# Expert blocks without a tail: no transposes of tail rows, and the activations' transposes behind the gathered rows'

## The chip, the cores and the metric

One core of one Trainium2 chip. The metric is the device time of one execution in microseconds (us), the median of several runs; smaller is better. The engines are named as in the profile: PE is TensorE (PEld its weight loads), DVE VectorE, ACT ScalarE, POOL GpSimd, SP SyncE. SP does nothing but issue the large transfers.

## The reference, cut to what matters

A trunk of one layer over 512 tokens of width 1024: a mixer (gated convolution and a recurrent scan), then a mixture of experts, then a norm. The change touches the mixture of experts only:

```
t      = RMSNorm(x)                       # 512 tokens x 1024
top 4 of 32 experts for each token, gates = softmax of the four
gu     = t[rows of e] @ w_gu[e] + b_gu[e] # 1024 -> 2048
act    = (clip(up) + 1) * (min(gate, 7) * sigmoid(1.702 * min(gate, 7)))
y      = act @ w_down[e] + b_down[e]      # 1024 -> 1024
x[row] += gate * y
```

All values are float32. An expert's weights are 12 MB, so the 32 experts have some 400 MB to be read once.

## The kernel before, in words

The mixer and the routing take the first third of the run. Then come 32 expert blocks, one for each expert. A block has 96 slots for tokens: a head of 64 and a tail of 32. `tail_of(n)` reads a flag that says whether block n has over 64 tokens. PE, DVE, ACT and POOL each read it on their own queue and branch on it (`of_tail`), so that a block without a tail skips most of the tail's work. The flags stand 32 words into `ints`, and block 32, which doesn't exist, reads as one without a tail.

**The data of a block.** Each slot's row is fetched as two half rows of 512 numbers by an indirect transfer of POOL: 128 partitions for the head (`xg_a`) and 64 for the tail (`xg_b`). PE turns them round by transposes in `transpose_x`: four of 128x128 into bank 5 and four of 64x64 into bank 6. DVE multiplies them with the norm's gain out of the banks into `xi_a` and `xi_b` (`x_ready`). `gate_up` multiplies them with the 8 pieces of `w_gu` (1 MB each) and adds the bias, DVE and ACT make the activations, `transpose_act` turns these round into bank 3 (head) and bank 4 (tail), ACT copies them to SBUF (`act_transposed`, semaphore `s_ate`), and `down` multiplies them with the 4 pieces of `w_down`.

**The order on PE.** One loop holds two steps. Step i does, in this order: the products that pick the slots' values of block i+3's rows (`slot_values`), `gate_up` of block i+1, then `down_block` of block i: `transpose_act(i)`, `transpose_x(i+2)`, the head's bias product, a wait for ACT's copy (`s_ate`), in a tailed block the tail's bias product, and the product with `w_down`. Steps 0 to 30 run so; step 0 stands before the loop, and the loop's body holds an odd step and then an even one. Block 31's `down_block` stands behind the loop, without a `transpose_x`.

**The other queues.** DVE's step i: the rows of block i+2 (`slot_rows`), the one-hot tables of block i+3, the activations of block i+1 (`swiglu`, which waits for `gate_up(i+1)` and for `transpose_act(i)`), `x_ready(i+2)`, then `finish_y(i)`. ACT's step: the copy of the transposed activations of block i, the sigmoid of block i+1, and y of block i. POOL: `gather(i+2)` (waits for the rows of block i+2 and for `transpose_x(i+1)`), then `scatter(i)`, which adds y to the sum in HBM. SP: each piece of weights is asked for as soon as PE has used the piece that lay in its place, in the fixed order up pieces 0 to 7, down pieces 0 to 3. There is one place for each up piece and two for each down piece.

Lines that the prediction speaks of: L1755 `slot_values`; L1767 and L1769 `transpose_x`, head and tail; L1782 and L1789 the products with `w_gu`, head and tail; L1796 and L1800 their bias; L1806 and L1809 `transpose_act`, head and tail; L1819 and L1825 the bias of the down product, head and tail; L1832 and L1840 the product with `w_down`, head and tail; L771 and L774 ACT's copy, head and tail; L790 y; L536 the gathers; L540 the additions to the sum; L1260 the copy in `finish_y`.

Of the kernel before, what the change touches and what calls it, by code (L numbers as in the profile page):

```python
# [11 lines left out]
P = 128  # L12
# [9 lines left out]
E = 32  # L22
# [3 lines left out]
HB = 32  # L26
SLOTS = HA + HB
UP_ROWS = 1
# [15 lines left out]
M_ID, M_HEAD, M_TRI, M_ONE, M_PACK, M_SPREAD, M_N = 0, 1, 2, 3, 4, 8, 12  # L44
# [10 lines left out]
def build(nc, x, w_in, pcol, consts, masks, iota, wa_up, g_up, w_out, w_router, b_router,  # L55
# [4 lines left out]
    with ctx:  # L60
# [11 lines left out]
        mats = sb("tables", [P, M_N, P])  # L72
# [5 lines left out]
        def bank(b, lo=0, hi=512):  # L78
            return psum[:, b * 512 + lo:b * 512 + hi]

        ident = mats[:, M_ID, :]
# [49 lines left out]
        xg_a, xg_b = area[:, 21248:21760], area[0:2 * HB, 21760:22272]  # L131
        xi_a = area[:, 22272:22784].rearrange("p (k s) -> p k s", k=KD)
        xi_b = area[:, 22784:23040].rearrange("p (k s) -> p k s", k=KD)
# [70 lines left out]
        u_ready, t_ready, x_ready = ([sem(f"{n}_ready{c}") for c in range(2)] for n in ("U", "T", "X"))  # L204
# [635 lines left out]
        def _(dve):  # L840
# [354 lines left out]
            def slot_rows(n, col):  # L1195

                dve.wait_ge(s_idx, n + 1)
                if not first(n):
                    dve.wait_ge(s_gath, 32 * n)
                nc.vector.tensor_copy(picked[:, :, 0:6], bank(6, 256, 268).rearrange("p (m v) -> p m v", m=2))  # L1200
                dve.drain()
                rows = row_f[:, :, 0]
                tt(rows, picked[:, :, 2], i_neg, ALU.mult)
                nc.vector.reduce_sum(gate_tab[:, :, col], picked[:, :, 3:6], AX.X)
                dve.drain()
                tt(rows, rows, picked[:, :, 0], ALU.add)
                dve.drain()
                tt(rows, rows, picked[:, :, 1], ALU.add)
                dve.drain()
                tt(row_g[:, :], rows, i_row, ALU.add)  # L1210
                tt(row_tab[:, :, col], rows, i_row, ALU.add)
                dve.drain().then_inc(s_row, 1)  # L1212
# [4 lines left out]
            def gained(dst, b, s):  # L1217
                return tt(dst.rearrange("p (f k) s -> p k f s", f=2),
                          bank(b, 0, 8 * s).rearrange("p (k f s) -> p k f s", f=2, s=s),
                          pc[:, PC_GX:PC_GX + KD].rearrange("p (f k o) -> p k f o", f=2, o=1)  # L1220
                          .to_broadcast((P, 4, 2, s)), ALU.mult)

            def x_ready(n, read):
                dve.wait_ge(s_xt, n + 1)
                if not first(n):
                    dve.wait_ge(s_gu, read)
                gained(xi_a, 5, HA)
                gained(xi_b, 6, HB)
                dve.drain().then_inc(s_xti, 1)

            def bias_of(dst, col, done):
# [50 lines left out]
            for m in range(2, T // SLOTS + 1):  # L1282
                dve.drain()
                stt(nbx, cnt, float(m * SLOTS), nbx, ALU.is_gt, ALU.add)
            x_ready(0, 0)
            slot_rows(1, slice(1, 2))
            select_slots(slice(2, 3))
            dve.drain()
# [27 lines left out]
            ts(ext_m, ext_m, 1.0, float(SLOTS), ALU.subtract, ALU.mult)  # L1316
            dve.drain().then_inc(extra_known, 1)
            of_tail(tail_of(0), lambda tail: swiglu(0, tail))
            x_ready(1, 1)
            bias_of(bsel_g, expert(slice(1, 2)), s_bg)  # L1320

            def step(i):
                slot_rows(i + 2, bass.ds(i + 2, 1))
                select_slots(bass.ds(i + 3, 1))
                if not first(i):
                    dve.wait_ge(s_dn, i)
                bias_of(bsel_d, expert(bass.ds(i, 1)), s_bd)
                of_tail(tail_of(i + 1), lambda tail: swiglu(i + 1, tail))
                x_ready(i + 2, i + 2)
                bias_of(bsel_g, expert(bass.ds(i + 2, 1)), s_bg)  # L1330
                of_tail(tail_of(i), lambda tail: finish_y(i, tail, bass.ds(i, 1)))

# [9 lines left out]
            def extra_block(j):  # L1342
                e, m = ext_e[:, bass.ds(j, 1)], ext_m[:, bass.ds(j, 1)]
                dve.drain()
                ts(extab[1][:, 0, :], i_exp[:, 0:E], e, None, ALU.is_equal)
                dve.drain()
                mask = extab[1][:, 0:1, :].to_broadcast((P, NT, E))
                tt(t_a, rank1[:, :, 0:E], mask, ALU.mult)
                tt(t_b, gate, mask, ALU.mult)
                dve.drain()  # L1350
                nc.vector.reduce_sum(r1, t_a, AX.X)
                nc.vector.reduce_sum(gx, t_b, AX.X)
                dve.drain()
                ts(r1, r1, m, None, ALU.add)
                bf16_parts(lambda p: slotd[:, :, 3 + p], gx, gr, gx)
                dve.drain()
                one_hots(lambda a: r1[:, a:a + 1])
                slot_rows(j + E + 1, slice(XB, XB + 1))
                x_ready(j + E + 1, j + E)
                dve.wait_ge(s_gu, j + E)  # L1360
                bias_of(bsel_g, e[0:3 * E, :], s_bg)
                swiglu(j + E, True)
                dve.wait_ge(s_dn, j + E)
                bias_of(bsel_d, e[0:3 * E, :], s_bd)
                finish_y(j + E, True, slice(XB, XB + 1))
# [17 lines left out]
        def _(pe):  # L1383
# [3 lines left out]
            for a in range(NT):  # L1387
                pe.wait_ge(h_ready, a + 1)
                for k in range(KD):
                    last = nc.tensor.transpose(bank(k, a * P, (a + 1) * P), xa[:, a, k * P:(k + 1) * P], ident)  # L1390
# [40 lines left out]
            for g in range(NG):  # L1431
# [15 lines left out]
                for q in range(g * GQ, (g + 1) * GQ):  # L1447
                    b = fill(("p", q))
                    m0 = (q - g * GQ) * P
                    for k in range(KD):  # L1450
                        last = mm(bank(b), wbuf[g % 4][:, k, m0:m0 + P], hT[:, k, :], start=(k == 0), stop=(k == KD - 1))  # L1451
# [279 lines left out]
            for a in range(NT):  # L1731
                last = nc.tensor.transpose(bank(b, a * E, (a + 1) * E), lgts[:, a * P:(a + 1) * P],
                                           mats[0:E, M_ID, 0:E])
# [6 lines left out]
            def tail_of(n):  # L1740
                return pe.value_load(ints[0:1, bass.ds(n + 32, 1)], min_val=0, max_val=1)
# [17 lines left out]
            def piece(t, k, rows):  # L1759

                return t.rearrange("q (m i r) -> q m i r", i=P, r=rows)[:, k // rows, :, k % rows]

            def transpose_x(n):

                pe.wait_ge(s_gath, 32 * n + 32)
                for k in range(4):
                    nc.tensor.transpose(bank(5, k * P, (k + 1) * P), piece(xg_a, k, UP_ROWS), ident)  # L1767
                for k in range(4):
                    last = nc.tensor.transpose(bank(6, k * 2 * HB, (k + 1) * 2 * HB), piece(xg_b, k, UP_ROWS),  # L1769
                                               mats[0:2 * HB, M_ID, 0:2 * HB])  # L1770
                last.then_inc(s_xt, 1)

            def gate_up(n, tail):
# [71 lines left out]
            def of_tail(tail, what):  # L1845
                with pe.If(tail > 0):
                    what(True)
                with pe.Else():
                    what(False)
# [5 lines left out]
                pe.wait_ge(s_bg, n + 1)  # L1855
                of_tail(tail_flag, lambda tail: gate_up(n, tail))

            def down_block(n, tail, x_after, h, loads):
                pe.wait_ge(s_act, n + 1)
                if not first(n):  # L1860
                    pe.wait_ge(s_fin, n)
                transpose_act(tail)
                if x_after is not None:
                    transpose_x(x_after)
                pe.wait_ge(s_bd, n + 1)
                down(n, tail, h, loads)

# [1 line left out]
            pe.wait_ge(routed, 1)  # L1869
            pe.wait_ge(s_sel, 1)  # L1870
            slot_values()
            transpose_x(0)
            pe.wait_ge(s_xti, 1)
            pe.wait_ge(s_sel, 2)
            pe.wait_ge(s_row, 1)
# [1 line left out]
            pe.wait_ge(s_bg, 1)  # L1877
            of_tail(tail_of(0), lambda tail: gate_up(0, tail))
            pe.wait_ge(s_row, 2)
            transpose_x(1)  # L1880
            def step(i, h):
                this, following = tail_of(i), tail_of(i + 1)
                pe.wait_ge(s_xti, i + 2)
                pe.wait_ge(s_sel, i + 3)
                pe.wait_ge(s_row, i + 2)
                slot_values()
                up_block(i + 1, following)
                pe.wait_ge(s_row, i + 3)
                of_tail(this, lambda tail: down_block(i, tail, i + 2, h, i * 8 + 16 - 8 * h))

            step(0, 0)
            with pe.Fori(1, E - 2, 2) as i:
                step(i, 1)
                step(i + 1, 0)
            of_tail(tail_of(E - 1), lambda tail: down_block(E - 1, tail, None, 1, 8 * E))
            pe.wait_ge(extra_known, 1)
            n_extra = pe.value_load(ints[0:1, EXTRA:EXTRA + 1], min_val=0, max_val=EXTRA - 1)
            with pe.If(n_extra > 0):
                with pe.Fori(0, n_extra) as j:
                    pe.wait_ge(s_sel, j + E + 3)  # L1900
                    pe.wait_ge(s_row, j + E + 1)
                    pe.wait_ge(s_xti, j + E + 1)
                    slot_values()
                    pe.wait_ge(s_row, j + E + 2)
                    transpose_x(j + E + 1)
                    pe.wait_ge(s_xti, j + E + 2)
                    pe.wait_ge(s_free, j + E)
                    pe.wait_ge(s_bg, j + E + 2)
                    gate_up(j + E, True)
                    down_block(j + E, True, None, 0, j * 16 + 8 * E + 16)  # L1910


def tables():
# [81 lines left out]
```

## Time and profile before

| | |
|---|---|
| median of 3 runs | 1542.72 us (1538.22 to 1548.15) |
| the profiled execution | 1542.35 us, its span in the trace 1540.4 us |
| PE busy | 1390.7 us, 90% of the span |
| DVE, ACT, POOL busy | 32%, 13%, 18% |
| mean granted clock of PE | 0.962 of full speed |
| chain that ended last | PE 60%, issue 17%, DMA 15%, DVE 3%, the rest under 2% each |
| bytes | 443.75 MB read from HBM, 16.84 MB written |

The span is the profiled execution from its first to its last record; some 2 us of the device time lie outside it. A PE that is busy for 90% isn't at its peak, since its products overlap and waits shorter than their latency don't show. A transfer's time to landing runs from its issue by the queue to the last packet, so it includes the time it stood behind others.

### The profile page before, as it was taken

The numbers are of one execution on the slowest core, as the hardware profiler recorded it, in microseconds if no ns is written. First come the engines' busy times: TensorE is split into PE (matmuls) and PEld (weight loads), VectorE is DVE, ScalarE is ACT, GpSimd is POOL, SyncE is SP. The second block draws the span as 40 slices with busy tenths as digits, with TensorE's granted clock in tenths as the row PEclk, the third lists the DMA queues.
The fourth block names the chain that finished last, engine by engine and source line by source line (L and its number), as shares of the span: only waits on it lengthen the run. The fifth ranks groups of instructions, "written<-read, shape, count | busy, mean of one in ns | idle before, by whom it ended". The sixth has DMA issues, their size and how long they took to land.

```text
span 1540.4 us, 26576 instructions
## 1 busy us (share of the span) xinstructions
PE 1390.7 (90%) x10000; PEld 549.8 (36%) x10001; DVE 488.6 (32%) x1124; ACT 192.7 (13%) x346; POOL 271.3 (18%) x205
## 2 busy tenths in 40 slices
PE   6999987889756989999999999899989899999993
PEld 3444447775432323332322333232323222322320
DVE  1124546563444223222223222222322222322311
ACT  3003312331110000000010000000000000100012
POOL 0000028531501112111111121121112111111210
PEclk9999999999987999999999999999999999999996
DMA  8221010002567999999999999999999999999913
GB/s 333 77 82 55 28 55 5 4 3 47 207 251 314 366 414 415 408 415 414 415 411 373 393 407 414 413 408 413 416 414 415 411 414 413 415 407 395 391 55 125
DMA packets 75021, 454.79 MB, mean 295 GB/s; under 512 B 12670, under 2 KB 12670, under 8 KB 24048
## 3 DMA queue, kind: packets, MB, share of 16 engines
q1 hardware_dynamic: 63184, 432.90, 68.8%
q0 software_dynamic: 10624, 16.80, 4.6%
q10 hardware_dynamic: 1152, 4.19, 0.7%
q8 instruction: 48, 0.79, 0.2%
q14 instruction: 13, 0.11, 0.0%
HBM read 443.75 MB, written 16.84 MB: 299 GB/s over the span
## 4 chain that ended last, share of the span: by engine, by line
PE 60%; issue 17%; DMA 15%; DVE 3%; POOLq 1%; DVEq 1%; ACT 1%; POOL 1%; ACTq 0%; SPq 0%
PE psum L1782 21%; PE psum L1832 12%; DMA weight_ring<-in_w_gu 12%; PE psum L1789 7%; PE psum L1840 4%; PE psum L1668 3%; DMA work_area<-h_scratch,rows_to_gather 3%; DVE work_area L845 1%; PE psum L1767 1%; PE psum L1493 1%; PE psum L1806 1%; PE psum L1474 1%; PE psum L1504 1%; PE psum L1769 1%; PE psum L1796 1%
## 5 line engine op out<-in xcount | busy, mean ns | idle before, releaser
L1782 PE MATMUL psum<-weight_ring,work_area 128*64 128x512 f32 x2048 | 470.7, 606 | 29.5 <-DMA weight_ring<-in_w_gu 24.4
L1782 PEld LDWEIGHTS psum<-weight_ring,work_area 128*64 128x64 f32 x2048 | 139.6, 138 | 331.3 <-issue 281.5
L540 POOL DMA_INDIRECT sum_scratch<-work_area,rows_to_add x32 | 51.8, 1620 | 837.3 <-DVE tail_sums L853 449.0
L849 DVE TENSOR_SCALAR work_area<-psum 128x512 f32<-128x512 f32 (+1 forms) x48 | 31.6, 686 | 502.1 <-PE psum L1806 258.3
L1451 PE MATMUL psum<-work_area,weight_ring 128*128 128x512 f32 x416 | 183.1, 598 | 5.2 <-issue 2.7
L1789 PE MATMUL psum<-weight_ring,work_area 128*32 128x512 f32 x1024 | 123.1, 598 | 0.0
L1832 PE MATMUL psum<-weight_ring,work_area 128*64 128x512 f32 x512 | 122.9, 618 | 0.0
L1832 PE MATMUL psum<-work_area 128*64 128x512 f32 x512 | 122.1, 614 | 0.0
L1451 PEld LDWEIGHTS psum<-work_area,weight_ring 128*128 128x128 f32 x416 | 78.7, 192 | 108.8 <-issue 108.8
L771 ACT ACTIVATE work_area<-psum 128x512 f32<-128x512 f32 x32 | 19.1, 597 | 625.1 <-PE psum L1806 327.1
L536 POOL DMA_INDIRECT work_area<-h_scratch,rows_to_gather x62 | 64.1, 1033 | 37.5 <-DVEq L1212 18.9
L1832 PEld LDWEIGHTS psum<-weight_ring,work_area 128*64 128x64 f32 x512 | 34.3, 140 | 75.9 <-issue 75.2
L1832 PEld LDWEIGHTS psum<-work_area 128*64 128x64 f32 x512 | 34.2, 140 | 75.9 <-issue 75.4
L790 ACT ACTIVATE work_area<-psum,work_area 128x512 f32<-128x512 f32 x32 | 22.0, 687 | 305.2 <-PE psum L1840 200.9
L853 DVE SCALAR_TENSOR_TENSOR tail_sums<-psum,work_area 64x512 f32<-64x512 f32 x16 | 11.9, 743 | 151.5 <-ACT work_area L792 151.5
L1789 PEld LDWEIGHTS psum<-weight_ring,work_area 128*32 128x32 f32 x1024 | 26.7, 109 | 90.2 <-issue 90.2
L1668 PE MATMUL psum<-weight_ring,work_area 128*128 128x512 f32 x128 | 56.5, 596 | 0.0
L540 POOL DMA_INDIRECT sum_scratch<-tail_sums,rows_to_add x32 | 45.0, 1406 | 9.8 <-issue 9.8
L849 DVE TENSOR_SCALAR work_area<-iota_tables,work_area 128x256 bf16<-128x256 f32 x136 | 43.8, 382 | 0.0
L845 DVE TENSOR_TENSOR work_area<-psum,channel_params 128x512 f32<-128x512 f32 x74 | 38.8, 566 | 14.5 <-PE psum L1769 13.4
L1767 PE MATMUL psum<-tables,work_area 128*128 128x128 f32 x132 | 23.1, 303 | 20.3 <-DMA work_area<-h_scratch,rows_to_gather 20.3
L845 DVE TENSOR_TENSOR work_area<-work_area 128x512 f32<-128x512 f32 (+4 forms) x65 | 40.2, 639 | 3.9
(219 smaller groups left out, 1209.6 us busy)
## 6 DMA issues: line engine op xcount, KB each, us to landing
weight_ring<-in_w_gu SPq DMA_DIRECT2D x256, 1024.0 KB, 21.5
weight_ring<-in_w_down SPq DMA_DIRECT2D x64, 1024.0 KB, 20.6
work_area<-in_w_down SPq DMA_DIRECT2D x64, 1024.0 KB, 20.1
weight_ring<-in_w_in SPq DMA_DIRECT2D x13, 1024.0 KB, 5.0
work_area<-in_x SPq DMA_DIRECT2D x8, 512.0 KB, 5.0
weight_ring<-in_w_out SPq DMA_DIRECT2D x1, 4096.0 KB, 25.3
h_scratch<-work_area ACTq DMA_DIRECT2D x4, 512.0 KB, 7.4
sum_scratch<-work_area ACTq DMA_DIRECT2D x4, 512.0 KB, 9.3
```

The source lines that it names most:

```text
L536: pool.indirect_dma_start(xg, None, src, bass.IndirectOffsetOnAxis(ap=rows, axis=0), bounds_check=2 * T - 1, oob_is_err=False).then_inc(s_ ...
L540: pool.indirect_dma_start(dst, bass.IndirectOffsetOnAxis(ap=rows, axis=0), y, None, bounds_check=2 * T - 1, oob_is_err=False, compute_op=A ...
L790: last = nc.scalar.activation(y_a, bank(7), ACT.Copy, scale=gate_tab[:, 0, col])
L845: return nc.vector.tensor_tensor(out, a, b, op)
L849: return nc.vector.tensor_scalar(out, a, s1, None, op0)
L1451: last = mm(bank(b), wbuf[g % 4][:, k, m0:m0 + P], hT[:, k, :], start=(k == 0), stop=(k == KD - 1))
L1668: last = mm(bank(b), y_tiles[k][:, a * P:(a + 1) * P], wout_sb[:, k, n * 512:(n + 1) * 512], start=(k == 0), stop=(k == KD - 1))
L1767: nc.tensor.transpose(bank(5, k * P, (k + 1) * P), piece(xg_a, k, UP_ROWS), ident)
L1782: last = mm(half(f, c), xi_a[:, k, :], wgu_sb[:, k, c0:c0 + 512], start=(k == 0), stop=False, skip_group_check=True)
L1789: last = mm(quarter(q, 2), xi_b[:, k, :], wgu_sb[:, k, q * 512:(q + 1) * 512], start=(k == 0), stop=False, skip_group_check=True)
L1832: last = mm(half(f, 7), actT_a[:, k, :], wdn[h][:, k, f * 512:(f + 1) * 512], start=False, stop=(k == KD - 1), skip_group_check=True)
L1840: last = mm(quarter(q, 4), actT_b[:, k, :], wdn[h][:, k, f * 512:(f + 1) * 512], start=(k == 1), stop=(k0 == KD - 2), skip_group_check=True)
```

## The change

`transpose_x` and `x_ready` get the flag of the block whose rows they treat. Where it isn't set, the four transposes of tail rows (L1769) and DVE's multiplication of them are left out. The gathers are as before: the tail's rows are fetched all the same. On PE, `transpose_x(i+2)` leaves `down_block` and gets a branch of its own on the flag of block i+2, which stands ahead of the branch of `down_block(i)`. So the transposes of the gathered rows, and their wait for the gather, now come before the wait for the activations and their transposes, and the bias product of `down` follows directly on the transposes of the activations. PE and DVE each read one more flag at the beginning of their step.

```
-            def x_ready(n, read):
+            def x_ready(n, read, tail):
...
                 gained(xi_a, 5, HA)
-                gained(xi_b, 6, HB)
+                if tail:
+                    gained(xi_b, 6, HB)
                 dve.drain().then_inc(s_xti, 1)
...
             def step(i):
+                coming = tail_of(i + 2)
                 slot_rows(i + 2, bass.ds(i + 2, 1))
...
-                x_ready(i + 2, i + 2)
+                of_tail(coming, lambda tail: x_ready(i + 2, i + 2, tail))
...
-            def transpose_x(n):
+            def transpose_x(n, tail):
                 pe.wait_ge(s_gath, 32 * n + 32)
                 for k in range(4):
-                    nc.tensor.transpose(bank(5, k * P, (k + 1) * P), piece(xg_a, k, UP_ROWS), ident)
-                for k in range(4):
-                    last = nc.tensor.transpose(bank(6, ...), piece(xg_b, k, UP_ROWS), ...)
+                    last = nc.tensor.transpose(bank(5, k * P, (k + 1) * P), piece(xg_a, k, UP_ROWS), ident)
+                if tail:
+                    for k in range(4):
+                        last = nc.tensor.transpose(bank(6, ...), piece(xg_b, k, UP_ROWS), ...)
                 last.then_inc(s_xt, 1)
...
-            def down_block(n, tail, x_after, h, loads):
+            def down_block(n, tail, h, loads):
                 pe.wait_ge(s_act, n + 1)
                 if not first(n):
                     pe.wait_ge(s_fin, n)
                 transpose_act(tail)
-                if x_after is not None:
-                    transpose_x(x_after)
                 pe.wait_ge(s_bd, n + 1)
                 down(n, tail, h, loads)
...
             def step(i, h):
-                this, following = tail_of(i), tail_of(i + 1)
+                this, following, coming = tail_of(i), tail_of(i + 1), tail_of(i + 2)
...
                 up_block(i + 1, following)
                 pe.wait_ge(s_row, i + 3)
-                of_tail(this, lambda tail: down_block(i, tail, i + 2, h, i * 8 + 16 - 8 * h))
+                of_tail(coming, lambda tail: transpose_x(i + 2, tail))
+                of_tail(this, lambda tail: down_block(i, tail, h, i * 8 + 16 - 8 * h))
```

The calls outside the steps (blocks 0 and 1, and the extra blocks behind the loop) pass the flag as set and do what they did.

## Rows read from the trace of the kernel before

**Rows 1.** The page, part 2: what the DMA engines moved in 40 equal slices
```profile
GB/s 333 77 82 55 28 55 5 4 3 47 207 251 314 366 414 415 408 415 414 415 411 373 393 407 414 413 408 413 416 414 415 411 414 413 415 407 395 391 55 125
```
**Rows 2.** Waits of PE, 530 to 906 us (total, times, longest)
```profile
PE psum L1767 <- DMA work_area<-h_scratch,rows_to_gather: 6.9, 3, 2.6
PE psum L1782 <- issue: 3.9, 1, 3.9
```
**Rows 3.** Waits of PE, 906 to 1270 us
```profile
PE psum L1782 <- DMA weight_ring<-in_w_gu: 24.4, 23, 1.7
```
**Rows 4.** Waits of PE, 1270 to 1515 us
```profile
PE psum L1767 <- DMA work_area<-h_scratch,rows_to_gather: 2.5, 1, 2.5
PE psum L1782 <- DMA weight_ring<-in_w_gu: 1.2, 1, 1.2
```
**Rows 5.** DMA issues, 816 to 860 us: count, KB each, median us to landing
```profile
weight_ring<-in_w_down SPq DMA_DIRECT2D x4, 1024.0 KB, 5.2
```
**Rows 6.** DMA issues, 1000 to 1100 us
```profile
weight_ring<-in_w_gu SPq DMA_DIRECT2D x27, 1024.0 KB, 24.7
```
**Rows 7.** Groups by line, PE: transposes of tail rows, of tail activations
```profile
L1769 PE MATMUL psum<-tables,work_area 64*128 64x64 f32 x132 | 16.3, 248 | 0.0
...
L1809 PE MATMUL psum<-tables,work_area 64*128 64x64 f32 x64 | 11.1, 295 | 0.0
```
**Rows 8.** Timeline (start, us, engine, line): down block without a tail
```profile
920.26 0.75 PE L1806 MATMUL psum<-tables,work_area 128*128 128x128 f32 x4
...
920.85 0.60 PE L1767 MATMUL psum<-tables,work_area 128*128 128x128 f32 x4
921.05 0.60 ACT L771 ACTIVATE work_area<-psum 128x512 f32<-128x512 f32 x1 [14.40 <-PE psum L1806]
...
921.38 0.46 PE L1769 MATMUL psum<-tables,work_area 64*128 64x64 f32 x4
...
921.76 0.41 PE L1819 MATMUL psum<-work_area,bias_selector_down 96*64 96x512 bf16 x2
...
922.00 7.04 PE L1832 MATMUL psum<-work_area 128*64 128x512 f32 x32
```
**Rows 9.** Timeline, a step whose down block has a tail
```profile
1340.92 0.75 PE L1806 MATMUL psum<-tables,work_area 128*128 128x128 f32 x4
...
1342.33 0.60 ACT L771 ACTIVATE work_area<-psum 128x512 f32<-128x512 f32 x1 [23.34 <-PE psum L1809]
...
1342.82 0.38 ACT L774 ACTIVATE work_area<-psum 128x256 f32<-128x256 f32 x1
...
1343.53 0.39 PE L1825 MATMUL psum<-work_area,bias_selector_down 96*32 96x512 bf16 x2
...
1343.86 1.94 PE L1832 MATMUL psum<-weight_ring,work_area 128*64 128x512 f32 x8
```
**Rows 10.** Timeline, the step of block 31, behind the loop
```profile
1498.37 0.95 PE L1806 MATMUL psum<-tables,work_area 128*128 128x128 f32 x4 [2.67 <-DVE tail_sums L853]
...
1500.94 0.61 PE L1825 MATMUL psum<-work_area,bias_selector_down 96*32 96x512 bf16 x2 [0.39 <-ACT work_area L774]
...
1501.49 2.83 PE L1832 MATMUL psum<-work_area 128*64 128x512 f32 x6
```
**Rows 11.** Timeline, a step in which the gather came late
```profile
837.65 1.11 PE L1767 MATMUL psum<-tables,work_area 128*128 128x128 f32 x4 [2.56 <-DMA work_area<-h_scratch,rows_to_gather]
838.70 0.69 PE L1769 MATMUL psum<-tables,work_area 64*128 64x64 f32 x4
839.31 0.64 PE L1819 MATMUL psum<-work_area,bias_selector_down 96*64 96x512 bf16 x2
...
840.42 3.35 PE L1832 MATMUL psum<-weight_ring,work_area 128*64 128x512 f32 x8
```
**Rows 12.** Timeline, DVE: behind a branch, and behind a load and a branch
```profile
901.74 0.28 DVE L849 TENSOR_SCALAR bias_selector_up<-iota_tables 96x128 bf16<-96x128 f32 x1 [0.22 <-issue]
...
902.88 0.17 DVE L1260 COPY rows_to_add<-work_area 128x2 int32 x1 [0.86 <-issue]
```

More of the change, by code:

```diff
@@ L1284, in _ @@
                 stt(nbx, cnt, float(m * SLOTS), nbx, ALU.is_gt, ALU.add)
-            x_ready(0, 0)
+            x_ready(0, 0, True)
             slot_rows(1, slice(1, 2))
@@ L1318, in _ @@
             of_tail(tail_of(0), lambda tail: swiglu(0, tail))
-            x_ready(1, 1)
+            x_ready(1, 1, True)
             bias_of(bsel_g, expert(slice(1, 2)), s_bg)
             def step(i):
+                coming = tail_of(i + 2)
                 slot_rows(i + 2, bass.ds(i + 2, 1))
@@ L1358, in extra_block @@
                 slot_rows(j + E + 1, slice(XB, XB + 1))
-                x_ready(j + E + 1, j + E)
+                x_ready(j + E + 1, j + E, True)
                 dve.wait_ge(s_gu, j + E)
@@ L1761, in piece @@
                 return t.rearrange("q (m i r) -> q m i r", i=P, r=rows)[:, k // rows, :, k % rows]
-            def transpose_x(n):
+            def transpose_x(n, tail):
                 pe.wait_ge(s_gath, 32 * n + 32)
                 for k in range(4):
-                    nc.tensor.transpose(bank(5, k * P, (k + 1) * P), piece(xg_a, k, UP_ROWS), ident)
-                for k in range(4):
-                    last = nc.tensor.transpose(bank(6, k * 2 * HB, (k + 1) * 2 * HB), piece(xg_b, k, UP_ROWS),
-                                               mats[0:2 * HB, M_ID, 0:2 * HB])
+                    last = nc.tensor.transpose(bank(5, k * P, (k + 1) * P), piece(xg_a, k, UP_ROWS), ident)
+                if tail:
+                    for k in range(4):
+                        last = nc.tensor.transpose(bank(6, k * 2 * HB, (k + 1) * 2 * HB), piece(xg_b, k, UP_ROWS),
+                                                   mats[0:2 * HB, M_ID, 0:2 * HB])
                 last.then_inc(s_xt, 1)
@@ L1871, in _ @@
             slot_values()
-            transpose_x(0)
+            transpose_x(0, True)
             pe.wait_ge(s_xti, 1)
@@ L1879, in _ @@
             pe.wait_ge(s_row, 2)
-            transpose_x(1)
+            transpose_x(1, True)
             def step(i, h):
-                this, following = tail_of(i), tail_of(i + 1)
+                this, following, coming = tail_of(i), tail_of(i + 1), tail_of(i + 2)
                 pe.wait_ge(s_xti, i + 2)
@@ L1894, in _ @@
                 step(i + 1, 0)
-            of_tail(tail_of(E - 1), lambda tail: down_block(E - 1, tail, None, 1, 8 * E))
+            of_tail(tail_of(E - 1), lambda tail: down_block(E - 1, tail, 1, 8 * E))
             pe.wait_ge(extra_known, 1)
@@ L1904, in _ @@
                     pe.wait_ge(s_row, j + E + 2)
-                    transpose_x(j + E + 1)
+                    transpose_x(j + E + 1, True)
                     pe.wait_ge(s_xti, j + E + 2)
@@ L1909, in _ @@
                     gate_up(j + E, True)
-                    down_block(j + E, True, None, 0, j * 16 + 8 * E + 16)
+                    down_block(j + E, True, 0, j * 16 + 8 * E + 16)
 def tables():
```

## The prediction, made before the run

> **What bounds the kernel now.** I read the slices of the page first. In the block stage the memory moves 407 to 416 GB/s in nearly every slice; only the two slices of 808 to 885 us fall clearly lower, to 373 and 393, before the stream runs out near the end [rows 1]. So weights arrive at the memory's pace most of the time, and the question is where PE's time counts at all. PE's waits answer it. From 530 to 906 us PE waits for no weights, only for three gathers and once for its own instructions [rows 2]. From 906 to 1270 it waits for weights 23 times, 24.4 us [rows 3]. From 1270 to 1515 it waits for one piece of weights at the very start (1.2 us) and later for one gather [rows 4].
>
> The times to landing say the same from the side of the transfers. A piece asked for between 816 and 860 us lands 5.2 us later [rows 5]; between 1000 and 1100 us it takes 24.7 us [rows 6]. In the first stretch there is almost nothing ahead of it: PE frees places too late, the stream has caught up, and a later PE makes every later piece later. In the second a piece stands behind about ten others of 2.5 us each, which is 1 MB at 415 GB/s; there a PE that is later only shortens the line. From this I cut the run in three. **Stretch A**, up to the emptiest point of the stream (steps 0 to 10): PE's delay passes to the end through the stream. **Stretch B** (steps 11 to 23): it goes into PE's 24.4 us of waiting. **Stretch C** (steps 24 to 30): PE alone, all of it passes.
>
> **Which steps have what.** Four transposes of tail rows run for each of 33 blocks, and four of tail activations for 16 of the 32 [rows 7]. Going through PE's timeline step by step, L1809 stands in the down blocks of 1, 5, 6, 8, 9, 10, 15, 17, 19, 22, 24, 26, 27, 28, 30 and 31. "Coming" is the tail flag of block i+2. In stretch A, steps 0 and 2 have neither tail, 3, 4 and 7 only the coming one, 1, 5, 9 and 10 only the down block's, 6 and 8 both. In C, step 25 and 29 have only the coming one, 27 and 30 only their own, 24, 26 and 28 both. Steps 6 and 10 in A and 28 in C are those in which PE waits for the gather.
>
> **What is removed.** The four transposes of tail rows take 0.38 us of PE (921.38 to 921.76) [rows 8], and the multiplication on DVE some 0.3 us, which lies beside PE's down product (7.04 us) and costs nothing now. By itself that is 0.38 us for each step whose coming block has no tail: eight in A and C together.
>
> **What is moved.** Before, the transposes of the gathered rows stand between those of the activations and the product that needs ACT's copy of them. They cover that copy. Without a tail in the down block: L1806 begins at 920.26, ACT's copy runs from 921.05 to 921.65, and L1832 begins at 922.00, 1.74 us after L1806 [rows 8]. After the change, the x transposes come first (920.85 to 921.38, 0.53 us, and 0.38 more with a coming tail). Then L1806 to the start of ACT's copy 0.79, the copy 0.60, and about 0.1 until PE goes on. Together 2.02 us, or 2.40. The step is longer by **0.3 us, or 0.7 with a coming tail**, although in the first case four transposes are gone: only the head's bias product (0.24 us from start to start) is left as cover.
>
> With a tail in the down block: L1806 at 1340.92, ACT from 1342.33 and then from 1342.82 for 0.38, so to 1343.20, and L1832 at 1343.86, 2.94 us after L1806 [rows 9]. After: x 0.53, L1806 to the end of ACT 2.28, 0.05 until PE's L1825, and 0.33 from there to L1832 (1343.53 to 1343.86). Together 3.19, or 3.57: **+0.25 us, or +0.6**. This isn't a guess about an unseen wait. Block 31 runs today in the new order, without x transposes in between, and there PE stands 0.39 us for ACT's L774, at half clock, where its own part of the way is slower [rows 10].
>
> **The late gathers.** In step 10 PE waits 2.56 us for the gather and its clock falls: four x transposes take 1.05 us (837.65 to 838.70) where 0.53 is usual. From there to L1832 it is 2.77 us [rows 11]. The activations' transposes and ACT's copy were done inside that wait. After the change they follow it. The gather lands when it did, since it is issued behind the previous block's y. From its landing: x 1.05, with a coming tail 0.61 more, then the way of block 31, L1806 to L1832 at half clock, 3.12 us [rows 10]. Together 4.17, or 4.78: **+1.4 us in step 10, +2.0 in steps 6 and 28**.
>
> **What is added.** PE reads a third flag at the beginning of a step, and so does DVE. PE's loads show in no row. On DVE an instruction behind a branch stands 0.22 us, one behind a branch and a load 0.86 us, so a load is worth 0.64 us [rows 12]. The DMA page of the Trainium skill ("DMA: Bandwidth & Descriptors", Latency and other measured facts) puts the floor of such a load at about 600 ns; by that figure the six steps below would cost 3.6 us at most, beside 3.8 by the row. PE's queue runs ahead of its array, and two loads are hidden behind the end of the down product today. A third is free where that product is a long one of the head, and I take it as hidden there. In a tailed block the product ends with short tail products, and at the end of the loop's body the jump back comes on top. For the even steps with a tail (6, 8, 10, 24, 26, 28) I take 0.5 us of 0.64; the bounds are 0 and 0.64 for each of the 18 steps, so 0 to 11.5 us. The extra branch on PE, 0.22 us by DVE's row, stands behind 0.5 to 0.9 us of queued bias products: nothing. DVE's load lies in its wait for PE's slot values, and in tailed steps POOL is then still issuing the additions to the sum, which stand ahead of the gather on its queue. If that cover is gone, the gather is 0.64 us later in the three late steps, 1.9 us.
>
> **The sum.** A: 2 x 0.3 + 3 x 0.7 + 3 x 0.25 + 0.6 (step 8) + 2.0 + 1.4 = 7.45. C: 2 x 0.6 + 2 x 0.7 + 2 x 0.25 + 2.0 = 5.1. Loads: 6 x 0.5 = 3.0. Together 15.6 us on the profiled execution's 1542.35 us, **1558 us**. That execution is within 0.4 us of the median, so the ratio is 1.010.
>
> **Rivals.** (1) *The stream covers stretch A as well.* If the stream's two low slices aren't PE's doing but the transfers of gathers and additions, only C counts: 5.1 + 1.5 = 6.6 us, 1549 us. For it: the rate is high on both sides of the gap. Against: 5.2 us to landing. (2) *More waiting than I count.* Loads at their upper bound add 8.5 us. Steps with a late gather now have PE still for over 3 us, then once more for ACT, and may stay longer at half clock: L1832's first eight take 3.35 us there, 1.94 at full clock, 1.4 us more for each 1.94 us of work. Both together give 1565 to 1575. (3) *Faster:* ACT's copy doesn't expose PE after all. That needs the copy and its signals to fit beside the bias product, which would take a copy of under 0.2 us where ACT needs 0.60. Then each step saves its 0.38 and nothing is paid: eight steps, some 3 us, 1539 us. Below 0.2 us of copy it decides for faster, above for slower; block 31's wait speaks against it. (4) *Instruction fetch.* Once PE stood 3.9 us in an up product for its own instructions [rows 2]. The Trainium skill ("Runtime: NRT & Kernel Launch", Instruction fetch mechanics) says that a taken branch out of the prefetched window forces a fetch before the engine goes on. The trace shows one such stall in all its branches, so I don't expect one for each new branch. Five of them in A and C would add 19.5 us: 1578 us. (5) *The flags are nearly all set, or the branch isn't taken*, so nothing is left out: excluded by the 16 of 32 [rows 7], and it would leave the moved part as it is.
>
> **How the numbers follow.** Forecast 0.47, rival 1 0.26, rival 2 0.15, rival 3 0.07, rival 4 0.05. Within 1% is about what a measurement of this kernel can't tell from no change; the bound is 1558.2, in the middle of the forecast. So slower by over 1%: half of the forecast, rivals 2 and 4, 0.45. Within 1%: the other half, rival 1, most of rival 3, 0.51. Faster by over 1% needs something that I don't see: 0.04. The range takes in rival 1 with the loads at nothing (1547) and rival 2 up to 1570.
>
> **What the trace after would show.** L1769 for 17 blocks instead of 33 (64 + 4 or so matmuls). A wait of PE for ACT's L771 or L774 of 0.4 to 0.7 us in every step: without it the forecast falls. Gather waits of PE longer by 0.6 to 1.3 us, and now ahead of L1806. Waits for weights in stretch B smaller in total by about 7 us. A gap of 0.5 us ahead of L1755 or L1782 in the even tailed steps. Pieces asked for near 830 us landing 5 us later, as now, but 7 to 9 us later in the run. If A is covered by the stream, the last is missing, and waits for weights appear before 906 us.

## The result: 1.3% slower

| | before | after |
|---|---|---|
| median of 6 runs | 1545.12 us (1538.22 to 1548.15) | 1565.65 us (1557.69 to 1571.83) |
| profiled execution, span | 1542.35, 1540.4 us | 1567.1, 1565.1 us |
| ratio, 95% interval | | 1.0131 (1.0101 to 1.016) |

The change costs 20 us. The forecast was +15.6 us with a range of 1547 to 1570. The first thing to look at is the profile after, in the same views. Lines of PE's part are numbered two or three higher in the changed kernel: L1767, L1769, L1782, L1806, L1809, L1825 and L1832 of before are L1769, L1772, L1785, L1809, L1812, L1828 and L1835 now.

The page's slices of what the DMA engines moved, to be read beside [rows 1]:

```profile
GB/s 329 75 81 54 27 55 5 4 3 101 148 315 296 377 374 414 410 414 415 404 347 361 391 407 415 411 409 412 416 413 409 414 418 413 411 375 354 357 64 125
```

The low place of the stream is deeper: 347, 361 and 391 GB/s where there were 373 and 393, and the end is lower too (375, 354, 357 for 407, 395, 391). Between, nothing changed. So the memory isn't slower; PE asks for the weights later.

PE's waits from 530 to 906 us (total, times, longest), beside [rows 2]:

```profile
PE psum L1785 <- issue: 9.2, 3, 4.7
PE psum L1769 <- DMA work_area<-h_scratch,rows_to_gather: 8.2, 3, 3.7
PE psum L1828 <- ACT work_area L774: 3.3, 6, 0.6
PE psum L1835 <- ACT work_area L771: 2.1, 5, 0.4
PE psum L1757 <- issue: 0.9, 3, 0.3
```

The third and fourth lines did not exist before. PE stands for ACT's copy of the transposed activations, and going through the timeline one finds that in every step from 0 to 30, which is the end of rival 3. The last line is the third flag's load, in three steps. The gathers cost 8.2 us for 6.9. The first line is 9.2 us for 3.9, and nothing in the forecast stands for it.

From 906 to 1270 us, the waits for weights, beside [rows 3], and from 1270 to 1530 us, beside [rows 4]:

```profile
PE psum L1785 <- DMA weight_ring<-in_w_gu: 20.6, 23, 1.7
```
```profile
PE psum L1769 <- DMA work_area<-h_scratch,rows_to_gather: 4.6, 1, 4.6
PE psum L1828 <- ACT work_area L774: 3.3, 6, 0.6
```

The groups of transposes of tail rows, and of tail activations, beside [rows 7]: 17 blocks instead of 33 have the first, as the change says.

```profile
L1812 PE MATMUL psum<-tables,work_area 64*128 64x64 f32 x64 | 11.2, 303 | 0.0
L1772 PE MATMUL psum<-tables,work_area 64*128 64x64 f32 x68 | 8.2, 245 | 0.0
```

Now single steps. First one with neither tail (step 12), to be read beside [rows 8]:

```profile
908.10 0.66 PE L1769 MATMUL psum<-tables,work_area 128*128 128x128 f32 x4
908.59 0.64 PE L1809 MATMUL psum<-tables,work_area 128*128 128x128 f32 x4
909.16 0.41 PE L1822 MATMUL psum<-work_area,bias_selector_down 96*64 96x512 bf16 x2
909.27 0.60 ACT L771 ACTIVATE work_area<-psum 128x512 f32<-128x512 f32 x1 [14.80 <-PE psum L1809]
...
909.99 0.65 PE L1835 MATMUL psum<-weight_ring,work_area 128*64 128x512 f32 x2 [0.43 <-ACT work_area L771]
```

Eight transposes run here where there were twelve, since the four of tail rows are gone, and yet it takes 1.89 us from 908.10 to 909.99, where the twelve and the bias product took 1.74. The bias product ends at 909.57, and PE then stands 0.43 us until ACT's copy (909.27 to 909.87) is in. Then one with both tails (step 26), beside [rows 9]:

```profile
1359.18 0.66 PE L1769 MATMUL psum<-tables,work_area 128*128 128x128 f32 x4
1359.76 0.46 PE L1772 MATMUL psum<-tables,work_area 64*128 64x64 f32 x4
1360.15 0.74 PE L1809 MATMUL psum<-tables,work_area 128*128 128x128 f32 x4
...
1362.05 0.38 ACT L774 ACTIVATE work_area<-psum 128x256 f32<-128x256 f32 x1
1362.47 0.39 PE L1828 MATMUL psum<-work_area,bias_selector_down 96*32 96x512 bf16 x2 [0.62 <-ACT work_area L774]
...
1362.80 0.65 PE L1835 MATMUL psum<-weight_ring,work_area 128*64 128x512 f32 x2
```

It does exactly the transposes that it did before, in another order, and takes 3.62 us for 2.94. That is the cost of the order alone.

The late step of block 28, beside [rows 11]:

```profile
1431.53 1.11 PE L1769 MATMUL psum<-tables,work_area 128*128 128x128 f32 x4 [4.64 <-DMA work_area<-h_scratch,rows_to_gather]
1432.57 0.69 PE L1772 MATMUL psum<-tables,work_area 64*128 64x64 f32 x4
1433.19 1.13 PE L1809 MATMUL psum<-tables,work_area 128*128 128x128 f32 x4
...
1435.95 0.61 PE L1828 MATMUL psum<-work_area,bias_selector_down 96*32 96x512 bf16 x2 [0.39 <-ACT work_area L774]
...
1436.49 1.12 PE L1835 MATMUL psum<-weight_ring,work_area 128*64 128x512 f32 x2
```

The same step before:

```profile
1411.04 1.11 PE L1767 MATMUL psum<-tables,work_area 128*128 128x128 f32 x4 [2.46 <-DMA work_area<-h_scratch,rows_to_gather]
...
1413.81 1.12 PE L1832 MATMUL psum<-weight_ring,work_area 128*64 128x512 f32 x2
```

All of the activations' way now lies behind the gather's landing: 4.96 us from there to L1835, for 2.77. Last, the two products at the start of step 7, behind an even step with a tail:

```profile
723.76 0.34 PE L1757 MATMUL psum<-slot_values,work_area 128*128 128x6 bf16 x8 [0.30 <-issue]
724.24 0.65 PE L1785 MATMUL psum<-weight_ring,work_area 128*64 128x512 f32 x2
```

Before, there was no gap ahead of the first, and the second followed it at 0.28 us instead of 0.48. Together 0.5 us.

### The profile page after: what moved, and what is told of

Its sections match the earlier page's. It is cut to its first block, busy times and chain, and to the rows that moved or that the text cites. A ratio compares the mean times of both kernels' runs of the same rounds, so it can differ in the third digit from the quotient of the medians.

```text
span 1565.1 us, 26755 instructions
## 1 busy us (share of the span) xinstructions
PE 1389.2 (89%) x9936; PEld 546.4 (35%) x9937; DVE 476.8 (30%) x1108; ACT 192.9 (12%) x346; POOL 272.7 (17%) x205
## 4 chain that ended last, share of the span: by engine, by line
PE 57%; issue 18%; DMA 16%; DVE 3%; ACT 2%; DVEq 1%; POOLq 1%; POOL 1%; ACTq 0%; SPq 0%
PE psum L1785 19%; PE psum L1835 12%; DMA weight_ring<-in_w_gu 12%; PE psum L1792 7%; PE psum L1843 4%; DMA work_area<-h_scratch,rows_to_gather 3%; PE psum L1670 3%; DVE work_area L845 1%; PE psum L1769 1%; PE psum L1809 1%; PE psum L1495 1%; PE psum L1476 1%; PE psum L1506 1%; PE psum L1812 1%; DVE weight_ring L845 1%
## 5 line engine op out<-in xcount | busy, mean ns | idle before, releaser
L1785 PE MATMUL psum<-weight_ring,work_area 128*64 128x512 f32 x2048 | 472.5, 608 | 33.9 <-DMA weight_ring<-in_w_gu 22.9
L1785 PEld LDWEIGHTS psum<-weight_ring,work_area 128*64 128x64 f32 x2048 | 140.2, 139 | 336.8 <-issue 288.2
L1835 PE MATMUL psum<-weight_ring,work_area 128*64 128x512 f32 x512 | 123.5, 620 | 3.3 <-ACT work_area L771 3.3
L1835 PE MATMUL psum<-work_area 128*64 128x512 f32 x512 | 120.3, 607 | 3.4 <-ACT work_area L771 3.4
L1835 PEld LDWEIGHTS psum<-weight_ring,work_area 128*64 128x64 f32 x512 | 34.5, 140 | 80.8 <-issue 80.1
L1835 PEld LDWEIGHTS psum<-work_area 128*64 128x64 f32 x512 | 34.1, 137 | 78.3 <-issue 78.3
L1769 PE MATMUL psum<-tables,work_area 128*128 128x128 f32 x132 | 23.0, 300 | 23.8 <-DMA work_area<-h_scratch,rows_to_gather 23.7
```

What stands on the lines that cost most here:

```text
L1769: last = nc.tensor.transpose(bank(5, k * P, (k + 1) * P), piece(xg_a, k, UP_ROWS), ident)
L1785: last = mm(half(f, c), xi_a[:, k, :], wgu_sb[:, k, c0:c0 + 512], start=(k == 0), stop=False, skip_group_check=True)
L1835: last = mm(half(f, 7), actT_a[:, k, :], wdn[h][:, k, f * 512:(f + 1) * 512], start=False, stop=(k == KD - 1), skip_group_check=True)
```

## The experiments

Each was compared with the kernel before on its own chip; medians of before there were 1544.38, 1544.20 and 1542.43 us for the three groups below.

### Taking the change apart

**e1_reorder_only.** The move without the skip, the flags and the loads.

```
                 transpose_act(tail)
-                if x_after is not None:
-                    transpose_x(x_after)
...
                 pe.wait_ge(s_row, i + 3)
+                transpose_x(i + 2)
                 of_tail(this, ...down_block...)
```

> The kernel before with one edit: all eight transposes of the gathered rows stand ahead of the branch of the down block, with no flag, no branch and no third load. Theory (the lost cover of ACT's copy is the cost): x to the down product takes 2.4 to 2.5 us without a tail in the down block and 3.6 with one, against 1.74 and 2.93 before, so +0.7 us in every step, +1.4 to 2.0 in steps with a late gather; 11 steps up to the emptied stream and 7 at the end count: +13 to +17 us. Rival (the third load, the branch or instruction fetch is the cost): under +5 us.

Measured: 1575.68 us, ratio 1.0191 (1.0153 to 1.0228), +29 us by the ratio. The move alone costs more than the whole change; the skip gives a quarter to a third of it back. The steps are as expected, 2.49 us without a tail in the down block and 3.62 with one. Step 12:

```profile
916.19 0.66 PE L1767 MATMUL psum<-tables,work_area 128*128 128x128 f32 x4
...
918.68 0.65 PE L1832 MATMUL psum<-weight_ring,work_area 128*64 128x512 f32 x2 [0.43 <-ACT work_area L771]
```

It takes 2.49 us here and 1.89 in the changed kernel: in the new order the four transposes left out are worth 0.60 us and not only their own 0.38, since they cover nothing any more. That is the move's cost as expected; beyond the 17 us stand two things, seen in PE's waits from 530 to 906 us:

```profile
PE psum L1767 <- DMA work_area<-h_scratch,rows_to_gather: 13.1, 5, 3.4
PE psum L1782 <- issue: 6.0, 1, 6.0
```

PE waits for five gathers in place of three, 13.1 us for 6.9, and its stall for instructions is 6.0 us and stands in step 1, where the kernel before has its 3.9 us in step 2. These two are 8 of the 12 us; another 3.0 us stand behind the start of step 30, and their cause is open.

**e2_skip_in_place.** The skip without the move: the branch on the coming block stands where the transposes were.

```
                 transpose_act(tail)
+                if x_after is not None:
+                    of_tail(x_tail, lambda x: transpose_x(x_after, x))
...
-                of_tail(coming, lambda tail: transpose_x(i + 2, tail))
-                of_tail(this, lambda tail: down_block(i, tail, h, ...))
+                of_tail(this, lambda tail: down_block(i, tail, h, ..., i + 2, coming))
```

> The change without its move: the tail's transposes and DVE's multiplication are left out where the coming block has no tail, but the transposes of the gathered rows stay between those of the activations and the head's bias product. Theory: 0.1 to 0.4 us saved in 8 steps that count, 0.5 us paid for the third load in 6: -1 to +3 us. Rival (load, branch and fetch are the cost): +10 us or more.

Measured: 1547.51 us, ratio 1.0013 (0.9993 to 1.0032): no change, as the theory has it. Step 12 in this kernel:

```profile
888.01 0.74 PE L1809 MATMUL psum<-tables,work_area 128*128 128x128 f32 x4
888.59 0.60 PE L1769 MATMUL psum<-tables,work_area 128*128 128x128 f32 x4
888.79 0.60 ACT L771 ACTIVATE work_area<-psum 128x512 f32<-128x512 f32 x1 [14.40 <-PE psum L1809]
889.12 0.41 PE L1822 MATMUL psum<-work_area,bias_selector_down 96*64 96x512 bf16 x2
889.52 2.79 PE L1835 MATMUL psum<-weight_ring,work_area 128*64 128x512 f32 x12
```

1.51 us for 1.74. Even in the old place the skip gives 0.23 us and not 0.38, because four of the transposes are now too little to cover ACT's copy in full: the copy ends at 889.39 and L1835 begins 0.13 us later, where before 0.35 us lay between the two. So the skip, the extra branch and the load aren't the bulk of the change's cost; the move is.

**e3_third_load.** The kernel before, and PE reads `tail_of(i + 2)` as well, without using it.

> The kernel before with one more flag read by PE at the start of each step and nothing else. Theory: a gap of 0.3 us ahead of the slot products and 0.15 to 0.2 us ahead of the up product, only behind even steps with a tail; +2 to +4 us in all. Rival (the load is hidden as the two others are): no gap and 0 us. Second rival (the load shifts where instructions are fetched): a stall of PE for its own instructions of about 4 us that the kernel before doesn't have.

Measured: 1551.59 us, ratio 1.003 (1.0003 to 1.0057), +4.6 us by the ratio. The gap is there, in the places expected and nowhere else:

```profile
719.81 0.34 PE L1755 MATMUL psum<-slot_values,work_area 128*128 128x6 bf16 x8 [0.31 <-issue]
720.26 0.65 PE L1782 MATMUL psum<-weight_ring,work_area 128*64 128x512 f32 x2
```

This profile also has one stall for instructions more than before, 3.4 us ahead of L1806 in step 4, in the second pass of the loop, and the stall of step 2 is 5.6 us for 3.9. So the 4.6 us aren't the load's alone, and the second rival holds in part.

**a0_after_again.** The changed kernel, unchanged.

> The changed kernel once more, for a second profile and times beside the others on one chip. Theory (the stall of 4.2 us for instructions in step 1 and the longer one in step 2 belong to the change's code): both stand in this profile too. Rival (they come and go from run to run): one of them is missing or elsewhere. Time: +18 to +22 us over before in either case.

Measured: 1566.25 us, ratio 1.0141 (1.0109 to 1.0173). Its profiled execution was a short one, 1555.33 us, and the stall of step 1 is missing. PE's waits from 530 to 906 us:

```profile
PE psum L1769 <- DMA work_area<-h_scratch,rows_to_gather: 7.7, 3, 3.4
PE psum L1785 <- issue: 4.8, 2, 4.5
```

In the other profile the extra stall is this one, ahead of the up product of step 1:

```profile
532.86 0.76 PE L1785 MATMUL psum<-weight_ring,work_area 128*64 128x512 f32 x2 [4.23 <-issue]
```

So the rival holds: one of the two stalls comes and goes with the execution. The two profiled executions of the same kernel are 11.7 us apart in span: 1.0 us stands before step 0, 6.0 in step 1, 0.9 in step 2, 1.7 in step 24 and 1.1 in step 28, the rest in small pieces. The ten timed executions lie in two groups, three from 1555.33 to 1559.41 us and seven from 1564.73 to 1571.83.

### Where PE's time counts

Four kernels with PE's loop written as three, over steps 1 to 10, 11 to 22 and 23 to 30; in one of the three the eight transposes of the gathered rows are done three times. That is 1.95 us more of PE in a step, nothing waits on it, and it does the same work two more times.

```
-            with pe.Fori(1, E - 2, 2) as i:
-                step(i, 1)
-                step(i + 1, 0)
+            for lo, hi, times in ((1, 10, 3), (11, 22, 1), (23, 30, 1)):
+                with pe.Fori(lo, hi, 2) as i:
+                    step(i, 1, times)
+                    step(i + 1, 0, times)
```

> PE's loop over steps 1 to 30 written as three loops (1 to 10, 11 to 22, 23 to 30), nothing else: the base of the next three. Both theories: PE's steps as before; the first pass of each loop may fetch instructions once more, 0 to 6 us each. 0 to +10 us.

> The split kernel, with the eight transposes of the gathered rows done three times instead of once in steps 1 to 10: 1.9 us more of PE in each of ten steps, nothing waits on it. Theory (PE sets the pace up to the emptied stream, and its delay passes through it to the end): +15 to +19 us over the split kernel, and the start of step 23 as much later. Rival 1 of the prediction (the stream of weights covers that stretch): 0 to +5 us, with the delay gone by step 14.

> The same in steps 11 to 22: 1.9 us more of PE in each of twelve steps. Theory (the delay goes into PE's waits for weights, 24 us in that stretch): 0 to +5 us over the split kernel, with these waits down to a few us. Rival (a delay counts wherever it stands): +20 to +23 us.

> The same in steps 23 to 30: 1.9 us more of PE in each of eight steps. Theory (PE alone sets the end): +12 to +15 us over the split kernel. Rival (the weights arrive just in time there too): 0 to +5 us, with new waits for weights after step 25.

| kernel | median | PE's time added | over s0_split |
|---|---|---|---|
| s0_split | 1548.70 us | | (1.0032 of before) |
| s1_delay_early | 1563.49 us | 10 x 1.95 = 19.5 us | 14.8 us |
| s2_delay_middle | 1552.57 us | 12 x 1.95 = 23.4 us | 3.9 us |
| s3_delay_late | 1560.53 us | 8 x 1.95 = 15.6 us | 11.8 us |

Three quarters of a delay arrive at the end when it stands early or late, a sixth when it stands in the middle. PE's waits from 906 to 1270 us in s0_split, and in s2_delay_middle:

```profile
PE psum L1783 <- DMA weight_ring<-in_w_gu: 20.3, 18, 1.7
PE psum L1783 <- issue: 4.9, 1, 4.9
```
```profile
PE psum L1807 <- issue: 3.6, 1, 3.6
PE psum L1768 <- DMA work_area<-h_scratch,rows_to_gather: 2.4, 1, 2.4
```

The 20.3 us of waits for weights are gone without a remainder: the delay took their place. Both have one stall for instructions in the first pass of the third loop, which the single loop doesn't have. s1_delay_early has it too, with another of 3.3 us in step 12, and s3_delay_late doesn't. That bears on the 11.8 us: in s3's profile each of the steps 23, 25, 26, 27 and 29 is longer than in s0_split by the full 1.95 us, but step 24 is 3.5 us shorter, because s0_split's stall of 4.9 us stands there. So late in the run a delay passes in full in the steps that have it; as far as the profiles stand for the medians, the missing quarter is that stall of the base. Early, 16.0 of the 19.5 us are there at the start of step 11 and 14.8 from step 16 on. Rival 1 of the prediction falls with s1_delay_early, which kept 14.8 us and not under 5.

### The late gathers

**g1_gather_first** is the kernel before with POOL's loop turned by one; **g3_after_gather_first** is the changed kernel with the same edit.

```
             gather(2)
+            gather(3)
             scatter(0, tail_of(0))
-            with pool.Fori(1, E - 1) as i:
-                gather(i + 2)
+            with pool.Fori(1, E - 2) as i:
+                gather(i + 3)
                 scatter(i, tail_of(i))
+            scatter(E - 2, tail_of(E - 2))
             scatter(E - 1, tail_of(E - 1))
```

> The kernel before with POOL's loop turned by one: the gather of block i+3 is issued ahead of the two additions to the sum of block i, no longer behind them. Theory (a late gather costs its wait and a stretch at half clock, in three steps that count): the waits ahead of L1767 in steps 6, 10, 11 and 28 fall from 1.8 to 2.6 us to under 0.5 and the clock no longer falls there; -8 to -14 us. Rival (the gather's time to landing is set by the weights' transfers around it and not by its issue): the waits stay, 0 us.

> The changed kernel with the same turn of POOL's loop. Theory (of the change's 20 us, some 6 to 8 are paid in the late steps, where the work behind the gather grew, and the rest in the regular steps and the loads): against the turned kernel before it is +10 to +14 us; against the kernel before -2 to +6 us. Rival (the late steps have no part in the change's cost): +20 us over the turned kernel before.

Measured: g1 1534.08 us, ratio 0.9942 (0.992 to 0.9965), 8 to 9 us faster than before and the fastest of all. POOL issues the gather of block 8 at 682.64 where it had been 686.33:

```profile
682.64 1.19 POOL L536 DMA_INDIRECT work_area<-h_scratch,rows_to_gather  x1 [33.35 <-DVEq L1214]
684.14 0.98 POOL L536 DMA_INDIRECT work_area<-h_scratch,rows_to_gather  x1 [0.30 <-issue]
685.42 1.64 POOL L540 DMA_INDIRECT sum_scratch<-work_area,rows_to_add  x1 [0.30 <-issue]
```

PE's step 6 itself begins 1.7 us earlier here, so counted from its start the issue is 2.0 us earlier; the gather lands 13.4 us into the step for 17.7. No wait for a gather is left from 530 us on. PE's waits from 530 to 906 us, and from 906 to 1270:

```profile
PE psum L1784 <- DMA weight_ring<-in_w_gu: 6.9, 7, 1.6
PE psum L1784 <- issue: 4.1, 1, 4.1
```
```profile
PE psum L1784 <- DMA weight_ring<-in_w_gu: 28.1, 27, 2.5
```

Step by step, by the start of the slot products: at step 12 PE is 17 us ahead of the kernel before, and at step 16 only 4. It now waits for weights before 906 us, which it never did. The early gain is given back, because there the memory's rate is the next bound. At step 28 another 5 us come, and they stay.

g3: 1545.47 us, ratio 1.0009 (0.9992 to 1.0027). Beside g1 the change costs 11.4 us, beside the kernel before 20. The difference of 9 us isn't all the late steps' own. With the gathers early, PE has waits for weights before 906 us (6.9 us in g1, 1.9 in g3), and these take in some 5 us of the change's delay: counted from step 0, g3 is 7.4 us behind g1 at step 12 and 2.1 at step 14. The steps with a late gather are left with about 4 us of the 20: steps 6, 10 and 28 together are 7.5 us longer in the changed kernel than before (6.0 in its shorter profile), and 2.9 us longer in g3 than in g1.

### A version with the three parts put right

**h1_load_later** is e2 with PE's load of the coming flag behind the up product; **g2_best** is that with the gathers first.

```
-                this, following, coming = tail_of(i), tail_of(i + 1), tail_of(i + 2)
+                this, following = tail_of(i), tail_of(i + 1)
...
                 up_block(i + 1, following)
+                coming = tail_of(i + 2)
                 pe.wait_ge(s_row, i + 3)
```

> The skip in its old place, and PE reads the coming block's flag behind the up product and not at the step's start. Theory (the third load costs only where PE's queue is nearly empty, and here it is not): no gap ahead of the slot products, and the transposes' savings of 0.1 to 0.3 us in 8 steps are left: -1 to -3 us against before, 3 us under the skip with the load at the start. Rival (any third load costs): as that one, +2 us.

> The three together: tail transposes skipped in their old place, the flag read behind the up product, the gather ahead of the additions. Theory: the sum of the two last, -9 to -16 us against before, faster than both kernels of the study. Rival: the gain of the earlier gather is eaten by waits for weights, -3 us or less.

Measured: h1 1544.95 us, ratio 1.001 (0.9993 to 1.0027); g2 1537.75 us, ratio 0.9962 (0.9946 to 0.9978). No step has a gap ahead of the slot products any more, so the load is hidden there. But h1 isn't faster than before, where 1 to 3 us had been expected, nor than e2 by the 3 us of the load: the ratios are 1.001 and 1.0013. And g2 is slower than g1 by 3.7 us. g2 beats both kernels of the study; g1, without any skip, beats it. h1's profile has a stall in step 1 beside that of step 2, which all kernels but e1 have:

```profile
PE psum L1785 <- issue: 9.7, 2, 4.9
```

In the profiles g2 is 2.2 us behind g1 at the end, but 1.4 of these stand before step 0; g2 is 0.5 us ahead at step 12, counted from step 0, and 0.7 behind at step 14, after longer waits for weights. Why the skip with a hidden load comes out behind doing the transposes isn't settled.

## Why the prediction was right, and where it wasn't

**The direction and its cause held**, with less trust than they deserved: I had put 0.51 on a change within 1% and 0.45 on slower by more, and it is 1.3%. The measured 20 us lie between the forecast and rival 2. "They cover that copy" is what e1, e2 and the steps of the profile show: order alone +29 us, skip alone nothing. The regular steps against the forecast, from the first transpose to the product with `w_down`:

| down block's tail, coming tail | before | forecast | after |
|---|---|---|---|
| no, no | 1.74 us | 2.02 | 1.89 |
| no, yes | 1.74 | 2.40 | 2.49 |
| yes, no | 2.93 | 3.19 | 3.04 |
| yes, yes | 2.93 | 3.57 | 3.62 |

The two without a coming tail were priced 0.13 to 0.15 us too high: four transposes alone hand over to the next group in 0.49 us and reach ACT sooner (0.68 us from L1809 to the copy, 0.79 before).

**The third load held in the trace**, by place and size: 0.5 us behind even steps with a tail, nothing elsewhere. In the time of whole kernels its 3 us are not shown: e3 is 0.5 to 8.8 us slower by its interval, with a stall of its own, and hiding the load in h1 gave nothing that could be measured against e2.

**The three stretches held.** s1, s2 and s3 give 0.76, 0.17 and 0.76 of the added time. I had written 1, 0 and 1. How much PE loses on the kernel before in each stretch, from the starts of steps 0, 11 and 24 and the end of the span:

| stretch | forecast, loads included | shorter profile (a0) | longer profile |
|---|---|---|---|
| A | 9.0 us | 6.7 | 14.2 |
| B | 0 | 1.1 | 1.1 |
| C | 6.6 | 5.7 | 9.0 |

The forecast that the waits for weights in the middle would shrink by 7 us missed: they shrank by 3.8. In step 11 the gather came less late than before (1.7 us of wait for 2.6) and the clock didn't fall, so PE won 3.5 us back there, and spent them waiting for weights. The late rows of transfers agree with an emptied stream at about 830 us: 4.7 to 4.8 us to landing, for 5.2.

**The late steps** came out near the forecast together, 7.5 us (6.0 in a0) for 6.9, but not each. The way from the gather to L1835 was right (4.78 forecast, 4.96 measured in step 28), and steps 6 and 10 were 1.7 and 1.5 us longer where 2.5 and 1.9 were forecast with their loads. But step 28 was 4.3 us longer for 2.5. Rival 2 named the reason. The third number from the end is the granted clock in the 16 us from that gather's landing on, before:

```profile
1411.00:1427.00 16.00, 15.96 (x86) 4.58 (x86) 1.94 (x5) 0.00 (x0) 0.00 (x0) 0.82 1.00 418
```

and after:

```profile
1431.53:1447.53 16.00, 15.61 (x70) 5.16 (x72) 4.06 (x8) 1.50 (x3) 0.00 (x0) 0.70 0.82 329
```

A mean of 0.82 is 5.8 us at 1.2 GHz and the rest at 2.4; 0.70 is 9.6 us. The longer wait, and the second one for ACT soon after it, went with 3.8 us more at the lower level. Much of that lies in the way to L1835, which was priced at half clock. Behind L1835 it is 4.7 us for 2.9, and that costs 0.9. As much again comes from the gather itself, which lands 19.3 us into the step for 18.4; the forecast left its landing unchanged. a0 has both, smaller (3.2 us for the step).

**The term that was missing: instruction fetch in step 1.** The sum of the forecast, 15.6 us, is 4.4 us under the 20 of the ratio. In the short profile of the changed kernel (a0), the span is 13.0 us over that of before: without the stall, the listed terms are too high rather than too low. In the long one it is 24.7 us, with the stall of 4.23 us in step 1 and a further piece at half clock behind it, 6.0 us together; the longer steps 24 and 28 are most of the rest. I had put stalls for instructions at 0.05, as rival 4, with one for each of several branches; what came is one, in the first pass of the loop, and not in every execution. The stall stands ahead of block 2's up product, the variant without a tail, which is reached by a jump over the other one. The Trainium skill ("Runtime: NRT & Kernel Launch", Instruction fetch mechanics) has a taken branch out of the prefetched window force a fetch, and that fits the place; but the kernel before makes the same jump, and its profile has no stall there. So this cause is not shown. What stays open, too, is how often before, after, h1 and e1 have the stall. Only one or two executions of each were profiled; one of the two of the changed kernel, h1 and e1 show it; before, the other one of the changed kernel and all the rest don't. The two groups of times of the changed kernel would fit a share of seven in ten, and that is an inference; the six times of the kernel before, from 1538 to 1548 us, are spread over 10 us too.

## What to carry to other kernels

Work that stands between a producer and its reader is cover before it is cost: ask what waits behind it, and how long that takes, before moving or dropping it. Here 0.9 us of transposes hid a copy of 0.6 us and its signals; moved away, they exposed the copy, which cost more than leaving four of the eight out could save. Test where an engine's time counts by adding harmless work to one stretch at a time. And look for what is issued late before trimming what runs: turning two lines of POOL's loop gave 8 to 9 us, leaving out work gave nothing.

## What the runs showed of the hardware that I had not expected

- Two executions of one program differed by 11.7 us in span; 6.0 us of it were one stall of 4.2 us for instructions in the first pass of a loop and the half clock behind it.
- Waits of 0.43 and 0.62 us in every step left the clock at its upper level from 906 to 1270 us. Behind a wait of 2.5 us 5.8 us passed at 1.2 GHz; behind one of 4.6 us, with a second of 0.4 us after it, 9.6.
- PE's third load of a flag showed nowhere in 24 of the 31 steps and as 0.5 us in the other seven, which are those behind an even step with a tail.
